# First gate and up pair of each feed-forward stage on 64-row tiles, the halves of the contraction on different accumulator banks

**Profiler page.** The page is one execution under the profiler, slowest core; times in us unless marked ns, Lnnn a source line. Parts: engine busy times, 40 slices in busy tenths (PEclk is TensorE's granted clock), DMA queues, the critical chain, the costliest instruction groups (busy, mean ns, idle before and its releaser), DMA issues.

```text
span 2400.9 us, 31558 instructions
## 1 busy us (share of the span) xinstructions
PE 2386.1 (99%) x10840; PEld 1987.7 (83%) x10840; DVE 1731.7 (72%) x2356; ACT 1135.2 (47%) x1526; POOL 10.4 (0%) x23
## 2 busy tenths in 40 slices
PE   8999999999999999999999999999999999999999
PEld 7988888888888888888888888888888888888887
DVE  7778777877567756678897977777656765667875
ACT  7554545544444434445554445454444443444553
POOL 0000000000000000000000000000000000000000
PEclk9999999999999999999999999999999999999999
DMA  8645545555555665655556564565656565555654
GB/s 310 217 172 176 167 167 170 190 200 197 195 193 185 201 193 183 203 184 186 183 193 201 177 222 158 193 201 184 203 191 197 179 207 196 188 198 175 209 187 165
DMA packets 126283, 461.97 MB, mean 192 GB/s; under 512 B 14032, under 2 KB 14416, under 8 KB 125408
## 3 DMA queue, kind: packets, MB, share of 16 engines
q1 hardware_dynamic: 123360, 446.22, 55.9%
q0 software_dynamic: 2384, 13.68, 1.7%
q10 hardware_dynamic: 432, 0.59, 0.1%
HBM read 458.35 MB, written 2.10 MB: 192 GB/s over the span
## 4 chain that ended last, share of the span: by engine, by line
PE 94%; DVE 5%; ACT 0%; DMA 0%; issue 0%; ACTq 0%; DVEq 0%
PE acc L460 89%; DVE w_lo L1298 2%; PE acc L655 1%; DVE heads L1433 1%; PE acc L718 1%; PE acc L465 1%; PE po L701 1%; PE po L693 1%; PE pt L540 0%; PE pt L672 0%; DMA raw<-stream 0%; DVE tmp_c L1433 0%; PE acc L501 0%; PE acc L639 0%; DVE tmp_c L1947 0%; DVE tmp_a L1422 0%
## 5 line engine op out<-in xcount | busy, mean ns | idle before, releaser
L1298 DVE TENSOR_TENSOR w_lo<-raw,w_hi 128x1024 fp32r<-128x1024 f32 x844 | 1023.5, 1224 | 559.3 <-ACT w_hi L868 546.2
L868 ACT ACTIVATE w_hi<-raw 128x1024 fp32r<-128x1024 f32 x843 | 890.3, 1060 | 1054.8 <-PE acc L460 951.1
L460 PE MATMUL acc<-w_hi,norm_hi 128*128 128x512 f32 (+1 forms) x2232 | 869.1, 390 | 0.0
L460 PE MATMUL acc<-w_hi,norm_lo 128*128 128x512 f32 (+1 forms) x2232 | 865.6, 388 | 0.0
L460 PE MATMUL acc<-w_lo,norm_hi 128*128 128x512 f32 (+1 forms) x2232 | 594.3, 388 | 0.2
L460 PEld LDWEIGHTS acc<-w_lo,norm_hi 128*128 128x128 f32 x2232 | 417.5, 188 | 87.4 <-DVE w_lo L1298 1.8
L460 PEld LDWEIGHTS acc<-w_hi,norm_hi 128*128 128x128 f32 x2232 | 419.1, 188 | 85.1
L460 PEld LDWEIGHTS acc<-w_hi,norm_lo 128*128 128x128 f32 x2232 | 419.1, 188 | 85.1
L460 PE MATMUL acc<-w_hi,mix_hi 128*128 128x512 f32 x1088 | 426.1, 392 | 3.6 <-ACT w_hi L1111 2.5
L460 PE MATMUL acc<-w_hi,mix_lo 128*128 128x512 f32 x1088 | 424.7, 390 | 0.0
L460 PE MATMUL acc<-w_lo,mix_hi 128*128 128x512 f32 x1088 | 291.7, 390 | 0.0
(11 more groups left out here) (219 smaller groups left out, 916.2 us busy)
## 6 DMA issues: line engine op xcount, KB each, us to landing
raw<-stream SPq DMA_DIRECT2D x843, 512.0 KB, 3.9
x<-x_tok POOLq DMA_DIRECT2D x2, 2048.0 KB, 9.3
heads<-x_in POOLq DMA_DIRECT2D x4, 512.0 KB, 7.7
x<-mem_tok POOLq DMA_DIRECT2D x2, 1024.0 KB, 6.7
heads<-rows_in POOLq DMA_DIRECT2D x2, 1024.0 KB, 8.2
heads<-decay_in POOLq DMA_DIRECT2D x4, 512.0 KB, 5.1
heads<-mem_in SPq DMA_DIRECT2D x3, 512.0 KB, 11.0
out<-x SPq DMA_DIRECT2D x3, 512.0 KB, 5.1
```

The lines of the kernel that those rows point to most:

```text
L460: last = pe.matmul(acc[:, slot, c * NB:c * NB + width], a[:, k * T + c * P:k * T + (c + 1) * P], w[:, s, kk * width:(kk + 1) * width], sta ...
L868: act.activation(w_hi[:, (units.fixed - 1) % RING, :], src, ACT.Copy).then_inc(w_hi_ready, 1)
L1298: dve.tensor_tensor(w_lo[:, s, :], src, w_hi[:, s, :].bitcast(F32), ALU.subtract)\
```

**Old kernel.**

| what | value |
|---|---|
| time, median of 3 (lowest to highest) | 2400.67 us (2400.21 to 2401.22) |
| the profiled execution, its time / its span | 2402.68 us / 2400.9 us |
| TensorE busy / weight loads busy | 2386.1 us (99%) / 1987.7 us (83%) |
| VectorE / ScalarE busy | 1731.7 us (72%) / 1135.2 us (47%) |
| granted TensorE clock, mean | 0.999 |
| HBM, mean | 192 GB/s |

**Computes.**

```python
hf = rms_norm(x, g_ffn[layer])
x = x + (jax.nn.silu(hf @ w_gate[layer]) * (hf @ w_up[layer])) @ w_down[layer]
```

**Change tried.** In `two_by_rows` a gate unit and an up unit are worked on together. A matmul contracts 64 rows; one half (rows 0 to 63) is at bank `step` of the four (gate tile 0, gate tile 1, up tile 0, up tile 1) while the other (rows 64 to 127) is two banks on. The semaphore `rows_done` holds a step until the step two back has ended. Both units are released at the end of the pair (`w_used` by 2). Gate and up now end together, and ScalarE and VectorE read them at the end. The stream of weights alternates gate and up units.

```diff
--- before.py
+++ after.py
@@ -92,8 +92,7 @@
 UNITS = U_IN + U_UQ + U_UKV + 2 * U_X + U_RES + U_X + U_XO + U_MLP + U_IN2 + U_PLE + U_RES + U_MLP + U_RES
 
 
-FIRST_CUTS = ((0, 4), (4, 6), (6, 8))
-SECOND_CUTS = ((0, 6), (6, 8))
+FIRST_CUTS = SECOND_CUTS = tuple((i, i + 1) for i in range(8))
 DOWN_CUTS = ((0, 4), (4, 6))
 
 
@@ -224,6 +223,7 @@
         first_half_landed = sem("first_half_landed")
         raw_read = sem("raw_read")
         w_used = sem("w_used")
+        rows_done = sem("rows_done")
         block_taken = sem("block_taken")
         block_turned = sem("block_turned")
         hidden_turned = sem("hidden_turned")
@@ -425,7 +425,7 @@
 
         @block.tensor
         def _(pe):
-            units, blocks, operands, evicts, rotated = (Tally() for _ in range(5))
+            units, blocks, operands, evicts, rotated, stepped = (Tally() for _ in range(6))
             job = [0]
             norm, mix = (norm_hi, norm_lo), (mix_hi, mix_lo)
 
@@ -595,12 +595,47 @@
                     for back in (1, 0):
                         one_block(n_units, act, token_major=True, need=need, part=range(at, end), back=back * (i > 0))
 
-            def mlp(need, cuts):
+            def two_by_rows(n_units, act, need):
+
+                for _ in range(2):
+                    blocks.add()
+                    pe.wait_ge(block_taken, blocks.value(2))
+                slots = [(blocks.fixed - 2) % 2, (blocks.fixed - 1) % 2]
+                act_hi, act_lo = act
+                rows_of = (slice(0, P // 2), slice(P // 2, P))
+                for ki in range(n_units):
+                    units.add(2)
+                    pe.wait_ge(w_hi_ready, units.value())
+                    pe.wait_ge(*need(ki))
+                    pe.wait_ge(raw_read, units.value())
+                    ring = [(units.fixed - 2) % RING, (units.fixed - 1) % RING]
+                    for step in range(2 * TT):
+                        if step == 1 and ki:
+                            pe.wait_ge(w_used, units.value(2))
+                        elif step != 1 and stepped.fixed > 1:
+                            pe.wait_ge(rows_done, stepped.value(int(step > 1)))
+                        for kk in range(UK):
+                            k = ki * UK + kk
+                            for i, (w, a) in enumerate(((w_hi, act_hi), (w_hi, act_lo), (w_lo, act_hi))):
+                                for half in range(2):
+                                    block, t = divmod((step + 2 * half) % (2 * TT), TT)
+                                    r = rows_of[half]
+                                    last = pe.matmul(acc[:, slots[block], t * NB:(t + 1) * NB],
+                                                     a[r, k * T + t * P:k * T + (t + 1) * P],
+                                                     w[r, ring[block], kk * NB:(kk + 1) * NB],
+                                                     start=ki == 0 and step < TT and kk == 0 and i == 0,
+                                                     stop=ki == n_units - 1, skip_group_check=True)
+                        if step < 2 * TT - 1:
+                            last.then_inc(rows_done, 1)
+                            stepped.add()
+                    last.then_inc(w_used, 2)
+
+            def mlp(need, late):
 
                 for g, n in enumerate(GROUPS):
                     if g == 0:
-                        operands.add(len(cuts) - 1)
-                        two_in_parts(NU, norm, cuts, need)
+                        operands.add(late)
+                        two_by_rows(NU, norm, need)
                     else:
                         one_block(NU, norm, token_major=True)
                         one_block(NU, norm, token_major=True)
@@ -797,7 +832,7 @@
             cross(operand_need(base + 2), turn_x(NBD - 1))
             need = operand_need(operands.fixed)
             residual(CB // UK, mix, need=lambda ki: (head_split, MLA_H + UK * (ki + 1)))
-            mlp(need, FIRST_CUTS)
+            mlp(need, 2)
 
 
             need = operand_need(operands.fixed - (NBD - 1))
@@ -823,7 +858,7 @@
             pe.wait_ge(head_split, nth(len(JOBS), SPLIT))
             base = operands.fixed - 1
             output(lambda ki: (operand_ready, base + ki * UK // CB - 1), {3: lambda: turn_ret(1)})
-            mlp(operand_need(base + 2), SECOND_CUTS)
+            mlp(operand_need(base + 2), 1)
 
 
             base = operands.fixed - (NBD - 1)
@@ -975,10 +1010,10 @@
                 for g, n in enumerate(GROUPS):
                     nd = n * CB // UK
                     if g == 0:
-                        during(2 * NU - 3, at)
+                        during(2 * NU - 1, at)
                         wait_rows()
                         gate()
-                        split(3)
+                        split(1)
                         taken.add()
                     else:
                         split(NU - 1)
@@ -1506,10 +1541,9 @@
                 for g, n in enumerate(GROUPS):
                     nd = n * CB // UK
                     if g == 0:
-                        during(2 * NU - 3, at)
-                        gate(n_units=2 * NU - 2)
-                        split(2)
-                        take_times(2, tmp_b, tmp_a)
+                        during(2 * NU - 1, at)
+                        gate(n_units=2 * NU)
+                        take_times(0, tmp_b, tmp_a)
                         split(1)
                     else:
                         split(NU - 1)
```

**Estimate beforehand.** The prediction took TensorE, busy 99% of the span, as the bound. It summed entry 4 + exit 10.4 + ring 3.5 + clock 2 - saving 2 = about 18 us, and forecast 2417 us, range 2404 to 2445.

**Effect.** New time over old: 1.0139, so slower.

| what | before | after |
|---|---|---|
| median | 2400.81 us | 2434.10 us (2433.42 to 2434.99) |
| ratio, 95% interval | 1 | 1.0139 (1.0127 to 1.0151) |
| profiled execution, its time / its span | 2402.68 / 2400.9 us | 2433.93 / 2432.1 us |
| TensorE busy | 2386.1 us | 2396.7 us |
| VectorE / ScalarE busy | 1731.7 / 1135.2 us | 1732.4 / 1135.3 us |

A forecast was written before the change was run, and what follows sets the result against it.

The forecast's parts named there:

- The saving of 2 us: 384 pairs of 64-row matmuls in both stages: halves run side by side, saving 0 to 5.1 us, taken as 2.
- the exit: Stage's first pair, leaving: first slot comes free only after copy, table load, sigmoids and VectorE; near 5.2 us, 10.4 in sum.
- the clock term: After an idle of 5 us the clock may drop for a few matmuls: estimated 1 us a stage, 2 in the sum.
- the entry term: Entering each stage's first pair: TensorE waits for the ended block's addition and part of a subtraction; about 2 us a stage.
- the ring: Weight slots come free in pairs: some 2 to 3 us in the first stage, perhaps 1 in the second; 3.5 summed.

**Why the prediction was wrong in its size.**

The prediction said 2417 us, some 16 us slower. The kernel took 2434.10 us, 33.3 slower than 2400.81. The main cause is that gate and up now start and end together: with the end alone taken apart again the kernel took 2418.59 us, with start and end apart 2406.07 us, so these two joins and the lower clock behind them make some 28 of the 33.3 us. The direction was forecast right, and the loss is clear of noise (ratio 1.0127 to 1.0151), but it is under 2%.

**Right: what bounds the kernel, and that the halves overlap.** The prediction had TensorE as the limit and 213 to 226 ns for a pair of half matmuls. Measured: 227 ns. With full-row matmuls in the new order the kernel took 2433.41 us, against 2434.10 with the tiles, so splitting the rows has no measurable effect. The saving of 2 us that the sum took from the fixed 13 ns of a matmul was 0.

**Right: that the joins are the price, and the size of the exit.** The prediction said that both accumulator slots must be free at the start, and that gate and up end together, so that the gate's reading is bare: 10.4 us for two exits. Measured: 11.0 us. Where gate and up ended apart again (on full rows, which cost the same), the kernel took 2418.59 us, 15.5 us less. That is the largest part of the loss: the exits' waits, 11.0 us, and the slow matmuls behind them, 5.3 us by the trace.

**Failed: the clock term.** The prediction allowed an estimated 1 us a stage for matmuls at half speed after an idle of 5 us, 2 in all. The trace has 8.6 us: 2.6 and 2.7 behind the two exits, 1.6 behind the second entry, 1.7 behind one ring wait (for a weight unit) of 2.1 us. In these stretches the 512-column matmuls start 427 ns apart, not 227, and the granted clock is down to half. Filling the exit waits with 23 useless matmuls each took 4.6 us off the kernel. The Trainium skill, "TensorE: Matmul & The Clock Gate", What's actually happening, has these two levels, 1.2 and 2.4 GHz, and an idle engine falling to the lower; the trace agrees with both (512 columns in 427 ns are 1.2 GHz, behind idles of 5.3, 5.0 and 2.1 us). The miss was in the count: "a few" slow matmuls where each exit brought 12 of them, and one such stretch a stage where each had two. This term alone is 6.6 of the 15.4 us by which the sum of 17.9 fell short.

**Failed: the entry term.** The prediction took 2 us a stage, from the addition at the entry of the first stage. The first entry cost 2.3 us, the second 5.1: there VectorE finishes a norm and a subtraction before it comes to the addition. That was in the trace of before, here the stage's first matmul and the last addition ahead of the stage:

```profile
1578.41 0.39 PE L460 MATMUL acc<-w_hi,norm_hi 128*128 128x512 f32 x1
...
1582.25 1.22 DVE L1347 TENSOR_TENSOR x<-x,acc 128x1024 f32<-128x1024 f32 x1
```

The addition ended at 1583.47, 5.1 us after the matmul had started. It cost nothing then, as the gate's first six units covered it. Only the first stage had been looked at. This is 3.4 us.

**Low, and its reason open: the ring.** That the ring's slots come free in pairs was put at 3.5 us; the ring waits cost 5.0. With both joins apart and 64-row pairs only in the middle, the kernel took 2406.07 us, ratio 1.0023 (1.0013 to 1.0032), and 4.0 us of ring waits are left in it. The four largest of them end with the second unit's `w_lo`. The change also asks for both `w_lo` of a pair ahead of its first matmul, where the kernel before asked for each behind eight matmuls; at the longest wait both `w_hi` had been ready for 4 us. How much of the 5.0 us is this and how much the release in pairs was not tried.

Together: 6.6 (clock) + 3.4 (entry) + 2 (no saving) + 1.5 (ring) + 0.6 (exit) = 14.1 us, which with the sum of 17.9 makes 32.0 of the 33.3 measured. The forecast itself, 2417 us, was 1.6 us below that sum.

**What to carry to other kernels.**

Two accumulations that were staggered and are put in step lose the cover at both ends: the second slot must be free at the start, and the first one's reading is bare at the end. Price each join at each place where it occurs, from the time at which the reader really comes to it, and add half-speed matmuls behind each idle that it makes: behind 5 us of idle it was 7 to 12 matmuls here, 0.2 us each. When two units are worked on together, waiting for each operand where it is first read, and not for all of them at the head, looks cheaper; that was not tried here. In this kernel the full-depth contraction gained nothing from being cut into two row tiles that run beside each other, as a pair cost what the full matmul costs.

**What the runs showed of the hardware.**

- Two 64-row matmuls of 512 columns on different banks take one full matmul's time, 227 ns a pair (starts at 484.60, 484.82 and 485.05 in the change). The 13 ns that a matmul takes beyond its columns is not hidden by the other tile. With full-row matmuls in the same order the kernel took the same time (2433.41 against 2434.10 us).
- An idle of 2.1 us was followed by half speed in one place and by full speed in another of the same run. Timeline of TensorE after, at the first entry and at the longest ring wait:

```profile
442.28 0.50 PE L623 MATMUL acc<-w_hi,norm_hi 64*128 64x512 f32 x2 [2.12 <-DVE x L1382]
442.59 0.42 PE L623 MATMUL acc<-w_hi,norm_lo 64*128 64x512 f32 x2
...
467.94 0.68 PE L623 MATMUL acc<-w_hi,norm_hi 64*128 64x512 f32 x2 [2.14 <-DVE w_lo L1333]
468.35 0.69 PE L623 MATMUL acc<-w_hi,norm_lo 64*128 64x512 f32 x2
468.78 0.69 PE L623 MATMUL acc<-w_lo,norm_hi 64*128 64x512 f32 x2
```

  In the run with 23 matmuls added behind each first pair, whose work up to there is the same, it was the other way round:

```profile
441.86 0.49 PE L623 MATMUL acc<-w_hi,norm_hi 64*128 64x512 f32 x2 [2.12 <-DVE x L1385]
...
443.69 0.70 PE L623 MATMUL acc<-w_hi,norm_lo 64*128 64x512 f32 x2
444.11 0.70 PE L623 MATMUL acc<-w_lo,norm_hi 64*128 64x512 f32 x2
...
469.11 0.50 PE L623 MATMUL acc<-w_hi,norm_hi 64*128 64x512 f32 x2 [2.16 <-DVE w_lo L1336]
469.42 0.43 PE L623 MATMUL acc<-w_hi,norm_lo 64*128 64x512 f32 x2
```

  The entry was followed by half speed, from 443.7 on, 1.8 us after the work had begun again, and the ring wait by full speed. So neither the length of such an idle nor the work ahead of it decides alone. What does stays open.
- Pairs of half matmuls slow down with the clock like full ones: 427 ns a pair, from 468.35 to 468.78.
